# Set-up activations moved behind the square of head block 3, and residual loads of the output stages issued three blocks ahead

### Which function is being tuned?

```python
for layer in range(DEPTH):
    hn = rms_norm(h, norm_mix_pre[layer])
    m = even_mixer(hn, ...) if layer % 2 == 0 else odd_mixer(hn, ...)
    h = h + rms_norm(m, norm_mix_post[layer])
    f = swiglu(rms_norm(h, norm_ffn_pre[layer]), w_gate[layer], w_up[layer], w_down[layer])
    h = h + rms_norm(f, norm_ffn_post[layer])
```

### What does the change do?

The step `setup` with part 0 (two tiny activations on ScalarE and five tiny operations on VectorE) stands after `pre1` of head block 3 instead of before `pre1` of head block 1. In the three output stages made by `beside_outputs`, the load of a residual block is issued three blocks before its use instead of two (`blocks` has 2 as its default). The output stage of half 0 of layer 0, which already has four, is untouched.

```diff
@@ -288,7 +288,6 @@
             self.hload(it)
         self.pre1(head[0])
         self.pre2(head[0])
-        self.add("setup", part=0)
         self.pre1(head[1])
         self.weights_from.append(len(self.steps))
         self.add("pause")
@@ -302,6 +301,7 @@
         self.add("pause")
         self.add("pause")
         self.pre1(head[3])
+        self.add("setup", part=0)
         self.turned(head[1])
         self.evicted(head[1])
         self.pre2(head[3])
@@ -411,7 +411,7 @@
     def beside_outputs(self, ffn, order, o, d, start):
 
         self.banks_for_outputs()
-        both = self.blocks([o + (b,) for b in range(NB)] + [d + (b,) for b in range(NB)], lag=3)
+        both = self.blocks([o + (b,) for b in range(NB)] + [d + (b,) for b in range(NB)], lag=3, ahead=3)
         alone = 2 * len(order) - ALONE
         self.beside(ffn, order, [(itertools.islice(both, NB), NB, start, alone)], start=start, stop=alone)
         self.banks_for_mixing()
```

### What does the profiler show before the change?

The page is one execution under the profiler, slowest core; times in us unless marked ns, Lnnn a source line. Parts: engine busy times, 40 slices in busy tenths (PEclk is TensorE's granted clock), DMA queues, the critical chain, the costliest instruction groups (busy, mean ns, idle before and its releaser), DMA issues.

```text
span 1335.5 us, 18669 instructions; the slowest of 8 cores (1329.4 to 1335.5 us)
## 1 busy us (share of the span) xinstructions
PE 1295.3 (97%) x6325; PEld 601.3 (45%) x6452; DVE 583.2 (44%) x806; ACT 502.3 (38%) x779; POOL 228.9 (17%) x509
## 2 busy tenths in 40 slices
PE   6899999999999999999999999999999999999997
PEld 2344444444444444444444444444444444444443
DVE  4888535666653355223472345323363222221122
ACT  5888446887542242221252242221143111111111
POOL 3323222000221130021131121011021102000000
PEclk9999999999999999999999999999999999999999
DMA  8999699434785459526486629826286629962032
GB/s 174 174 191 215 159 201 168 86 64 87 192 201 132 139 116 169 99 48 127 90 228 148 157 96 160 147 35 113 59 213 165 159 93 173 173 109 50 17 111 95
DMA packets 53231, 178.13 MB, mean 133 GB/s; under 512 B 6161, under 2 KB 6289, under 8 KB 52882
## 3 DMA queue, kind: packets, MB, share of 16 engines
q0 software_dynamic: 30672, 97.14, 45.3%
q1 hardware_dynamic: 22320, 79.73, 16.9%
q10 hardware_dynamic: 146, 0.05, 0.0%
HBM read 240.47 MB, written 33.55 MB: 205 GB/s over the span
## 4 chain that ended last, share of the span: by engine, by line
PE 85%; DMA 5%; DVE 4%; issue 2%; ACT 1%; POOL 1%; DVEq 0%; ACTq 0%; POOLq 0%; SPq 0%
PE psum L925 41%; PE psum L996 23%; PE psum L934 11%; PE psum L984 6%; DMA wring<-w_outs 2%; PE psum L964 2%; DMA WORK<-hbuf 2%; PE psum L1006 1%; DVE psum L1188 1%; DVE WORK L1209 1%; DMA WORK<-x 1%; DVE WORKB L1220 1%; POOL wring L1389 1%; DMA VEC<-vecs 1%; DVE A L1292 0%
## 5 line engine op out<-in xcount | busy, mean ns | idle before, releaser
L925 PE MATMUL psum<-XN,wring 128*128 128x512 bf16 x2757 | 627.5, 379 | 8.7 <-ACT XN L1049 1.9
L925 PEld LDWEIGHTS psum<-XN,wring 128*128 128x128 bf16 x2816 | 273.5, 98 | 330.8 <-issue 8.5
L996 PE MATMUL psum<-wring,A 128*128 128x512 bf16 x1380 | 303.1, 379 | 1.5
L1226 DVE TENSOR_TENSOR A<-A,psum 128x512 bf16<-128x512 bf16 x176 | 120.3, 686 | 300.5 <-PE psum L925 299.5
L1054 ACT ACTIVATE A<-psum 128x512 bf16<-128x512 f32 x176 | 104.8, 597 | 371.6 <-PE psum L925 371.4
L934 PE MATMUL psum<-XN,wring 128*128 128x512 bf16 x872 | 207.4, 383 | 6.8 <-DMA wring<-e_in 3.5
L996 PEld LDWEIGHTS psum<-wring,A 128*128 128x128 bf16 x1408 | 137.1, 98 | 162.1
L1188 DVE TENSOR_TENSOR psum<-psum,GAIN 128x1024 f32<-128x1024 f32 x63 | 77.6, 1232 | 257.7 <-ACT WORKB L1028 257.7
L1028 ACT ACTIVATE WORKB<-psum 128x1024 bf16<-128x1024 f32 x63 | 64.4, 1022 | 325.3 <-PE psum L996 245.5
L1365 POOL TENSOR_SCALAR STAT<-STAT 128x1 f32<-128x1 f32 x143 | 31.4, 219 | 678.7 <-ACT WORKB L1028 511.4
L934 PEld LDWEIGHTS psum<-XN,wring 128*128 128x128 bf16 x896 | 86.2, 98 | 111.0 <-issue 12.2
(11 more groups left out here) (124 smaller groups left out, 610.8 us busy)
## 6 DMA issues: line engine op xcount, KB each, us to landing
wring<-w_gu POOLq DMA_DIRECT2D x88, 512.0 KB, 17.0
hbuf<-WORK SPq DMA_DIRECT2D x48, 512.0 KB, 5.1
WORK<-hbuf SPq DMA_DIRECT2D x48, 512.0 KB, 6.1
wring<-w_dn POOLq DMA_DIRECT2D x44, 512.0 KB, 6.9
WORK<-x SPq DMA_DIRECT2D x32, 512.0 KB, 8.8
wring<-e_in POOLq DMA_DIRECT2D x40, 256.0 KB, 13.4
wring<-w_outs POOLq DMA_DIRECT2D x20, 512.0 KB, 5.5
out<-WORK SPq DMA_DIRECT2D x15, 512.0 KB, 2.9
```

Source lines behind the costliest of these rows:

```text
L925: ins = e.matmul(ps(s.bank), lhsT=W[:, c, s.up * P:(s.up + 1) * P], rhs=XN[s.half][:, c, toks(s.tile)], start=(c == 0), stop=(c == KC - 1))
L996: ins = e.matmul(ps(it.pair + q), lhsT=A[:, it.b // 4, c, blk(it.b % 4)], rhs=W[:, c % 2, q * NT:(q + 1) * NT], start=(c == 0), stop=(c == ...
L1226: e.tensor_tensor(out=a, in0=a, in1=ps(s.bank), op=ALU.mult).then_inc(sems["up"], 1)
```

### How fast was the old version?

| what | before |
|---|---|
| median of 3 executions | 1337.39 us (1337.32 to 1340.7) |
| profiled execution, its own time | 1337.06 us |
| its span, slowest core | 1335.5 us (cores 1329.4 to 1335.5) |
| TensorE busy | 1295.3 us, 97% |
| VectorE, ScalarE, GpSimd busy | 44%, 38%, 17% |
| TensorE share of the chain that ended last | 85% |
| granted TensorE clock, all cores | 0.998 to 0.999 |
| TensorE's first input projection | 19.96 us from the start |
| residual loads among the long pieces of the chain | 11.26 us from 669.56, 11.42 us from 980.28 |

### Did it help?

The kernel needs nearly the same time, 0.19% less.

| | before | after |
|---|---|---|
| median (11 and 12 executions) | 1337.83 us | 1335.67 us |
| ratio, after to before | | 0.9981, 95% interval 0.9973 to 0.9989 |
| profiled execution, its own time | 1337.06 us | 1334.90 us |
| its span, slowest core | 1335.5 us | 1333.4 us |
| mean over cores of ScalarE's first copy of a projection (its line 1059) | 23.07 us | 22.68 us |

Some executions, in which the cores of one die show a lower granted clock and take longer, are left out of all times here. The change takes 0.19% off, about 2.5 us (1.5 to 3.6). The last four lines of the table come from the starts of the same ScalarE instructions on each core in the two profiled executions; a stage is the time between two gate activations that enclose it: on the profiled core from 639.95 to 703.03 us and from 950.68 to 1013.91 us before, from 639.45 to 701.77 us and from 949.42 to 1011.74 us after.

The account below looks back on a forecast made before the run. The prediction took TensorE, busy 97% of the span, to bound the kernel. Set-up 0.5, two late loads 1.0 and third stage 0.2 made 1.7 us off 1337.4, some perhaps swallowed: 1336.0 us, range 1333.8 to 1338.2 us.

Parts of the forecast that it names:

- TensorE bounds the kernel, so only its own waits can be won: Whole kernel: TensorE is busy for 97% of the span, so only its own waits can be won.
- Loads in layer 1: Two of three output stages have a late residual load on the chain; loading earlier gives about 1.0 us together.
- one 0.59 us wait: Output stages: the worst residual load held VectorE 2.63 us, but TensorE waited only 0.59 us, behind VectorE, after it.
- a load issued one block earlier lands in time: Output stages: a residual load issued one block (5.2 us) earlier arrives before VectorE needs it.
- The other output stage: Third of the three output stages: the earlier residual load gives perhaps 0.2 us.
- The set-up: Start: block 1's square about 0.9 us sooner, about 0.4 us given back on VectorE, first projection about 0.5 us sooner.
- The caution that a transfer-heavy first stage may swallow it: First stage: being DMA-heavy, it may swallow some of the 1.7 us summed gain.
- The strongest way to end slower: Loads wait for stores, delay later stores, collide with weight transfers; TensorE waits 1 us in three stages, set-up gives nothing: 1340.5 us.

### Why was the prediction right?

Forecast was 1336.0 us, 1.4 us less than before, in a range of 1333.8 to 1338.2 us; measured was a median of 1335.67 us, with a ratio that puts the gain at 2.5 us (1.5 to 3.6). The main cause of the measured gain is that residual blocks of the layer 1 output stages no longer reach VectorE late: with the loads alone moved the kernel took 0.9974 of the time of before (0.9964 to 0.9985), with the set-up alone moved 0.9995 (0.9986 to 1.0003). The mechanism was right; that the sum came so near is in part luck, as its largest term was too small while the two others hardly show.

- **TensorE bounds the kernel, so only its own waits can be won.** Right. Its order of work and its instructions are the same, and the two kernels run in step between the places where a wait went away. On the profiled core the lead is 0.07 us at the first gate row, 0.50 us from 225 us on, 1.26 us from 702 us on and 2.14 us from 1012 us to the end. It grows in steps, not along the way.
- **Loads in layer 1, expected at 1.0 us for both stages.** Right in mechanism, too small in size. The step that was off is reading one stage's gain from one 0.59 us wait: the two stages gave 0.76 and 0.91 us on the profiled core, and on the mean of all cores 0.59 and 0.67 us. What counts is the slowest core. Before, VectorE waited 6.1 to 10.0 us for residual blocks between 640 and 1015 us, depending on the core; after, it waited 0.4 us on one core and nothing on seven (so the step "a load issued one block earlier lands in time" held). In each pair of neighbouring cores, one was 2.1 to 4.3 us behind at its first gate row already (126.6 against 124.5 us in the first pair), and these four lost 1.8 us on average in the two stages, the other four 0.7 us; in the kernel with the set-up alone moved it was 1.9 and 0.7 us. The late cores set the kernel's time, so it gained more than a mean core did: over all executions with the loads alone moved, the later core of each pair ended 2.8 us sooner and the earlier one 0.8 us. The Trainium skill's "HBM Reference", section "Specifications (TRN2)", says that the two cores of a memory domain share its bandwidth. The pattern by pairs in the kernel before agrees with that, but in the kernel after both cores of one pair were late (127.7 and 127.0 us), and no run here took a neighbour's traffic away, so that cause is not shown.
- **The other output stage, expected at 0.2 us.** Nothing: that of layer 0 lies in the stretch from 225 to 483 us of the profiled core, which took 257.2 us before and after on every core. Before, one of its blocks was late too, on five of the eight cores, by 0.2 to 1.5 us, but that stayed within VectorE's slack and TensorE lost nothing by it. With one block of lead it cost 13.9 us there.
- **The set-up, expected at 0.5 us.** On the way there the steps held. The square of block 1 moved forward by 1.24 us (0.9 expected), GpSimd's roots and weight transfers followed, the five VectorE operations gave about 0.25 us of it back (0.4 expected: GpSimd's root for block 3 came 0.91 us sooner, the scaling only 0.66 us), and the first projection came 0.66 us sooner on the profiled core and 0.39 us on the mean core. Whether this reaches the end stays open. On the profiled core only 0.07 us were left at the first gate row; over the cores the mean there went from 125.79 to 125.91 us, which says nothing beside a spread of 4 us between cores. Over five kernels, the two with the set-up moved behind average 125.72 us there and the three with it in its old place 125.87 us. With the set-up alone moved, the mean span of all cores and executions fell by 0.3 us, with a standard error of 0.2 us: 0.5 us is not ruled out, and neither is nothing. The caution that a transfer-heavy first stage may swallow it is not supported: with the set-up put in front of block 0, a start 1.88 us late became a first gate row 2.43 us late, about 1.2 to 2.2 us more at the end, and 1.8 us more on the mean of the cores.
- **The strongest way to end slower** was a load that waits in SyncE's order for a store and holds back the stores behind it. It is in the trace, with loads 1.6 to 5.8 us behind the store they follow in the queue between 663 and 680 us. The one block that still came late on the profiled core, by 0.42 us at 678.19 us, is one whose load was held back so, by 1.6 us; TensorE did not wait for it.

On the profiled core 0.43 us more were gained between 184 and 225 us. That stretch, where blocks of `x` are loaded for the second half, has nothing of the change. It takes 41.05 us on the quick cores of every run and up to 42.6 us on others, and its mean over the cores is 41.28 us before and after, so it is spread and not gain.

### What carries over to other kernels?

Where the bounding engine is busy 97% of the time, look at waits one engine away: a late load that holds an in-order VectorE is nearly hidden in the shares, but the bounding engine pays the part above the slack. In the same kernel with one block of lead it paid more than the waits: its granted clock fell to half (1.2 instead of 2.4 GHz) for 24 us in all on the slowest core, during and right after idle times of 2.4 to 5.8 us. Give a prefetch a lead that covers the slowest landing in the busiest stretch (11 to 16 us here, at a median of 7) and not the median one, and judge it on all cores, since a program's time is that of its unluckiest core. A gain at the very start of less than half a microsecond can't be told from the spread between cores of one profile when they differ by 4 us soon after; the mean over all cores and executions tells more (0.3 us with a standard error of 0.2 us here), and so does making the wait larger, as with the late set-up.

### What did the runs show of the hardware that was not expected?

- The same 512 KB block load took from 3.2 to 15.2 us from issue to landing between 640 and 1015 us (median 6.9 us), in one kernel on one core. Issued 4.6 us sooner into the same stretch, the block asked for at 669.56 us before was ready only 2.7 us sooner.
- With one block of lead for the residual loads, TensorE's granted clock fell from 1.00 to 0.50 (2.4 to 1.2 GHz) in five stretches on the slowest core, 24 us in all. Each began during, or within 0.5 us after, an idle time of TensorE of 2.4 to 5.8 us; 16 products that take 3.62 us took 5.30 us behind one of them. So a wait of TensorE can cost more than its length. In the kernel before and the kernel after, no core shows such a stretch between 130 us and the last products.
- With all residual blocks in time, the output stages of layer 1 took 62.31 or 62.32 us on each of eight cores, in two kernels; and the last stretch, nearly all products, repeated within 0.04 us between cores (237.25 to 237.29 us). At a granted clock of 0.999 the cores are that alike, and what set them apart in the output stages was the wait for residual blocks.
